# A hybrid encoder step on eight cores: the sample streams moved to the even cores, and gMLP work placed in the odd cores' opening

## The diff under test

- The sample leaves the odd cores. An even core takes 8 streams as a full supertile of 256 rows, number `SI = 3` of its row of 19. Its states are handled in two chunks of four streams (`ms.j`, `hu.j`, `shd` once per chunk), and it gets orders of its own (`SAM0`, `SAM1`). The bf16 states and the second gate matrix go through DRAM scratch.
- The row now ends with a prompt supertile, in the orders `FIN0`, `FIN1` and a five-step `END`.
- Odd cores: `part1(0)` and `part1(1)` are replaced by a written-out `START`, which holds both v chunks of supertile 0 and tiles 0 and 1 of its g and u; the later list skips what is already placed.
- Loads: `w_ada` and the nine projection blocks arrive as host-made blocks that are contiguous in each partition; the small constants are one load; the dt columns are a 128x128 load of their own, ahead of the blocks; a half of g or u waits for its own half; odd cores load v ahead of g.

```diff
-    return [(0, split, 2, 0), (split, FULL - split, 2 * split - FULL + 2, 256 * split)]
+    return [(0, split + 1, 2, 0, 1), (split, FULL - split, 2 * split - FULL + 2, 256 * split, 0)]
...
+ORDERS["tail"]["START"] = """
+rv.F.1 sq.F.1 xb.0.0 dt.0 xb.0.1 tp.0.0 xa.0.0 xs.F.1 dq.0 xb.0.2 sl.0.0 dp.0 cu.0 xa.0.1 ce.0 ev.F.1.0 tr.F.1.0 xa.0.2 tr.F.1.1 sq.M.0 tp.0.1 tp.0.2 rv.M.0 sl.0.1 xs.M.0 sl.0.2 ev.F.1.1 xb.0.3 tp.0.3 xa.0.3 xa.0.4 ev.M.0.0 xb.0.4 tr.M.0.0 tr.M.0.1 sl.0.3 tf.0.0 sl.0.4 xb.1.0 tf.0.1 xa.1.0 tp.0.4 ev.M.0.1 xd.0.0 hc.1 ws.1.0 tb.0 hd.0 ws.1.1 bt.0 tp.1.0 xd.0.1 xb.1.1 sq.F.2 ws.1.2 rv.F.2 sl.1.0 vs.0.0 dt.1 v.0.0 g.0.0 dq.1 tp.1.1 ms.0 xb.1.2 xs.F.2 xa.1.1 dp.1 cu.1 ws.1.3 vn.0.0 ce.1 hu.0 vs.0.1 v.0.1 xa.1.2 sl.1.1 ge.0.0 ev.F.2.0 tr.F.2.0 sl.1.2 tr.F.2.1 u.0.0 xa.1.3 vn.0.1 tp.1.2 ue.0.0 ev.F.2.1 xb.1.3 sl.1.3 xa.1.4 g.0.1 xb.1.4 tp.1.3 tp.1.4 ue.0.1 u.0.1 ge.0.1 sl.1.4
+""".split()
...
+ORDERS["head"]["FIN0"] = """
+hd lx tb bt o.0 tx o.1 em.0 mc cb o.2 sg.0 ew.0 mz o.3 sg.1 ew.1 zs ms hu em.1 oe ye.0 ym.0 m2 ye.1 ym.1
+""".split()
...
+ORDERS["head"]["SAM0"] = """
+tp.0 xb.0 lx xa.0 sl.0 tb bt o.0 tx o.1 em.0 mc xb.1 xa.1 tp.1 hc cb o.2 sg.0 ew.0 mz shd o.3 sg.1 ew.1 zs ms.0 hu.0
+tp.2 xb.2 ms.1 hu.1 xa.2 ms.2 hu.2 em.1 z.0 ms.3 hu.3 oe ye.0 ym.0 ze.0 gg m2 z.1 ze.1 ye.1 ym.1 sl.1 sl.2 gl
+""".split()
...
-        part1(0)
-        part1(1)
-        for step in (("sq", "M", 0), ("rv", "M", 0), ("xs", "M", 0), ("tr", "M", 0, 0), ("ev", "M", 0, 0),
-                     ("tr", "M", 0, 1), ("ev", "M", 0, 1)):
-            add(True, *step)
+        for token in orders["START"]:
+            kind, rest = entry(token)
+            add(True, kind, *rest)
...
-                    e.dma_start(out=wx[:, :, 0:512], in_=w_in_v[:, :, C_XBC:C_XBC + 512]).then_inc(d_wx[0], 16)
+                    load_block(wx, 0, B_X, d_wx[0])
...
+                    first, second = ((wv, B_V, d_wv), (wg, B_G, d_wg)) if nf else ((wg, B_G, d_wg), (wv, B_V, d_wv))
+                    for w_, blk, d_ in (first, second, (wu, B_U, d_wu)):
                         for hf in range(2):
-                            e.dma_start(out=w_[:, :, hf * 512:(hf + 1) * 512], in_=w_in_v[:, :, c_ + hf * 512:c_ + (hf + 1) * 512]
-                                        ).then_inc(d_, 16)
+                            load_block(w_, hf, blk + hf, d_[hf])
...
                         if N["dt"][step] == 1:
-                            e.wait_ge(d_wx[2], 16)
+                            e.wait_ge(d_wdt, 16)
...
+                    elif kind == "hu" and len(step) == 4:
+                        _, s, j, sq = step
+                        e.wait_ge(q_free, 2 * q_use[("ms", s, j, sq)])
+                        e.dma_start(out=ssms_o[4 * j + sq], in_=SH[sq][:]).then_inc(d_hs, 16)
```

More of the change, by code:

```diff
@@ new lines @@
+sg.1 ew.1 zs ms hu tp.2 xb.2 xa.2 em.1 z.0 oe ye.0 ym.0 ze.0 gg m2 z.1 ze.1 ye.1 ym.1 sl.1 sl.2 gl
+""".split()
+ORDERS["tail"]["HALF1"] = """
+hd tp.0 lx tb xb.0 tx bt xa.0 sl.0 o.0 o.1 em.0 mc cb xb.1 xa.1 tp.1 hc o.2 sg.0 mz ew.0 shd o.3 zs
+gl ms sg.1 ew.1 em.1 hu tp.2 xb.2 xa.2 z.0 oe sl.1 ye.0 ze.0 z.1 ze.1 ym.0 sl.2 m2 gg ye.1 ym.1
+""".split()
+ORDERS["tail"]["END"] = """
+o.-1.1.0 o.-1.1.1 o.-1.1.2 o.-1.1.3 oe.-1.1
+""".split()
+ORDERS["head"]["FIN0"] = """
+hd lx tb bt o.0 tx o.1 em.0 mc cb o.2 sg.0 ew.0 mz o.3 sg.1 ew.1 zs ms hu em.1 oe ye.0 ym.0 m2 ye.1 ym.1
@@ new lines @@
+""".split()
+ORDERS["head"]["FIN1"] = """
+hd lx tb tx bt o.0 o.1 em.0 mc cb o.2 sg.0 mz ew.0 o.3 zs ms sg.1 ew.1 em.1 hu oe ye.0 ym.0 m2 ye.1 ym.1
+""".split()
+ORDERS["tail"]["FIN0"] = """
+hd lx tb bt o.0 tx o.1 em.0 mc cb o.2 sg.0 ew.0 mz o.3 sg.1 ew.1 zs ms hu em.1 oe ye.0 ym.0 m2 ye.1 ym.1
+""".split()
+ORDERS["tail"]["FIN1"] = """
+hd lx tb tx bt o.0 o.1 em.0 mc cb o.2 sg.0 mz ew.0 o.3 zs ms sg.1 ew.1 em.1 hu oe ye.0 ym.0 m2 ye.1 ym.1
+""".split()
+ORDERS["head"]["SAM0"] = """
+tp.0 xb.0 lx xa.0 sl.0 tb bt o.0 tx o.1 em.0 mc xb.1 xa.1 tp.1 hc cb o.2 sg.0 ew.0 mz shd o.3 sg.1 ew.1 zs ms.0 hu.0
@@ L98, in __getitem__, with make_plan @@
         return self.at[step]
-def make_plan(nf, nm, LAG):
-    plan = []
+def make_plan(nf, nm, LAG, sm):
+    orders = ORDERS["tail" if nf else "head"]
+    plan, placed = [], set()
     with_dt = {k: k - LAG for k in range(LAG, 0)}
@@ L112, in f_ok @@
         return 0 <= s < nf
-    def m_ok(s):
-        return 0 <= s <= nm
     def add(ok, *step):
-        if ok:
+        if ok and step not in placed:
+            placed.add(step)
             plan.append(step)
[L121 to L223, removed]
@@ L229, in beside @@
     def beside(k0, m0):
-        for token in BESIDE:
+        for token in orders["BESIDE"]:
             kind, rest = entry(token)
@@ L249, in alone @@
         first = m == nm - 2
-        for token in ALONE:
+        for token in orders["ALONE"]:
             kind, rest = entry(token)
@@ L298, in make_plan @@
         with_dt[nf] = nm - 2
-        part1(nf)
+        for token in orders["MID"]:
+            kind, rest = entry(token)
+            if kind in ("sq", "rv", "xs", "tr", "ev"):
+                add(True, kind, "M", nm - 2 + rest[1], *rest[2:])
+            elif kind in ("g", "ge", "u", "ue", "v", "vs", "vn", "mx", "me"):
+                add(True, kind, nm - 2 + rest[0], *rest[1:])
+            else:
+                add(True, kind, nf + rest[0], *rest[1:])
         last_of_part1(nf + 1)
@@ L303, in make_plan @@
             for w in range(4):
-                add(True, "ws", k, w)
+                add(k or sm, "ws", k, w)
         for m in range(nm - 1):
@@ L310, in part2 @@
         a, b = i - 1, i - 2
-        cv = 1 <= i <= nm
-        zv = 1 <= i <= nm
         def conv(t, *what):
             for w in what:
-                add(cv and i < nm and not (i == 1 and t < 3), w, nf + i, t)
-        def sconv(*ts):
-            for t in ts:
-                add(i == nm, "xb", nf + nm, t)
-                add(i == nm, "xa", nf + nm, t)
-                add(i == nm, "tp", nf + nm, t)
-                if t:
-                    add(i == nm, "sl", nf + nm, t - 1)
+                add(i < nm and not (i == 1 and t < 3), w, nf + i, t)
         def half(j, c, t, order):
-            s_ = 0 <= a < nm or (a == nm and j == 0)
-            o_ = 0 <= c < nm or (c == nm and t == 0)
+            s_ = 0 <= a < nm
+            o_ = 0 <= c < nm
             p = 3 * j
-            nxt = (a, 1) if (j == 0 and a < nm) else (a + 1, 0)
-            zs_ = (2 * j, 2 * j + 1) if i < nm else (0, 1, 2, 3) if (i == nm and j == 0) else ()
+            nxt = (a, 1) if j == 0 else (a + 1, 0)
+            zs_ = (2 * j, 2 * j + 1) if i < nm else ()
             for token in order:
@@ L353, in half @@
                 elif kind == "m2":
-                    add(s_ and a < nm, "m2", *nxt)
+                    add(s_ and nxt[0] < nm, "m2", *nxt)
                 elif kind == "hc":
-                    add(j == 1 and i < nm, "hc", nf + i + 1)
+                    add(j == 1 and i + 1 < nm and not (sm and i + 1 in (SI, SI + 1)), "hc", nf + i + 1)
                 elif kind == "gg":
@@ L359, in half @@
                 elif kind == "gl":
-                    add(zv and j == 0, "gl", i)
+                    add(i < nm and j == 0, "gl", i)
                 elif kind in ("z", "ze"):
                     for z_ in zs_[1:] if n and kind == "z" else zs_[:1] if not n else ():
-                        add(zv, kind, i, z_)
+                        add(True, kind, i, z_)
                         if n:
-                            add(zv, "ze", i, z_)
-        add(i < nm, "hl", i + 1)
+                            add(True, "ze", i, z_)
+        add(sm and i == SI, "hc", nf + i + 1)
+        add(i < nm - 1, "hl", i + 1)
         add(i == 1, "gl", 0)
-        half(0, b, 1, HALF0)
-        half(1, a, 0, HALF1)
+        form = "FIN" if i == nm else "SAM" if sm and a == SI else "HALF"
+        half(0, b, 1, orders[form + "0"])
+        half(1, a, 0, orders[form + "1"])
     def tail():
-        for token in END:
+        for token in orders["END"]:
             kind, rest = entry(token)
@@ L392, in build @@
     nc = bass.Bass("TRN2", target_bir_lowering=False)
-    NMAX = max(nm for _, nm, _, _ in ROLES)
+    NMAX = max(nm for _, nm, _, _, _ in ROLES)
     def din(name, shape, dt=F32):
@@ L563, in build @@
         d_res, d_y = [sem("d_res0"), sem("d_res1")], [sem("d_y0"), sem("d_y1")]
-        d_sh = sem("d_sh")
-        d_shb, d_hs, d_out = (sem(x) for x in ("d_shb", "d_hs", "d_out"))
+        d_sh, d_gg, d_shs = sem("d_sh"), sem("d_gg"), sem("d_shs")
+        d_shb = sem("d_shb")
+        d_hs, d_out = sem("d_hs"), sem("d_out")
         minus_half, masks_bf, silu_c, exp_a, neg_a, zeroed = (
@@ L594, in build, with role, prompt_at, halo_no @@
         convp_done = sem("convp_done")
-        def role(nf, nm, LAG, base):
-            plan, with_dt = make_plan(nf, nm, LAG)
+        def role(nf, nm, LAG, base, sm):
+            plan, with_dt = make_plan(nf, nm, LAG, sm)
```

(115 more changed lines are left out.)

613 lines of the change are left out of this document (320 added, 293 removed).

## The program it belongs to

```python
h = rms_norm(x, g_pre) * (1 + scale[:, None]) + shift[:, None]
proj = h @ w_in
z, xbc, dt_raw, u, v, gt = jnp.split(proj, [i1, i2, i3, i4, i5], axis=-1)
xbc, conv_new = causal_conv(xbc, conv_prev, conv_w, conv_b)        # width 4, then silu
dt = jax.nn.softplus(dt_raw + dt_bias)
y, ssm_new = ssd_scan(xs, dt, a, bm, cm, ssm_prev)                 # 16 heads x 64, state 128
y = y + d_skip[:, None] * xs
ssd_out = y.reshape(bsz, L, SSD_WIDTH) * jax.nn.silu(z)
v_n = layer_norm(v, g_v, beta_v)                                   # also an output for the sample
gmlp_out = jax.nn.silu(gt) * u * gmlp_spatial(v_n, w_s, b_s)
mix = jnp.concatenate([ssd_out, gmlp_out], axis=-1) @ w_out
out = x + gate[:, None] * rms_norm(mix, g_post)
```

## Baseline

| | before |
|---|---|
| device time, median of 3 runs | 1456.35 us (1454.96 to 1456.65) |
| profiled execution, slowest core (5) | 1460.2 us |
| spans of the four even cores | 1400.3, 1402.9, 1404.3, 1404.4 us |
| spans of the four odd cores | 1453.6, 1455.2, 1460.2, 1451.7 us |
| core 5: TensorE busy | 1305.0 us (89%) |
| core 5: VectorE, ScalarE, GpSimd busy | 956.0, 831.7, 675.3 us |
| core 5: DMA | 136.41 MB, mean 93 GB/s |

### One profiled run, no edit

The page is one execution under the profiler, slowest core; times in us unless marked ns, Lnnn a source line. Parts: engine busy times, 40 slices in busy tenths (PEclk is TensorE's granted clock), DMA queues, the critical chain, the costliest instruction groups (busy, mean ns, idle before and its releaser), DMA issues.

```text
span 1460.2 us, 32455 instructions; the slowest of 8 cores (1400.3 to 1460.2 us)
## 1 busy us (share of the span) xinstructions
PE 1305.0 (89%) x11138; PEld 939.1 (64%) x11138; DVE 956.0 (65%) x1946; ACT 831.7 (57%) x1443; POOL 675.3 (46%) x499
## 2 busy tenths in 40 slices
PE   3856789998999899989999899999999999999875
PEld 1444565767677677767767666676667666677542
DVE  0155474777778678877875647777777777777643
ACT  1045463656676667567655456666656666667541
POOL 0221341534353443343422346666666666666564
PEclk9867799999999999999999989999999999999998
DMA  6998121433353222122302322222212212221123
GB/s 176 226 191 203 44 76 41 122 111 95 80 145 88 73 74 99 48 74 88 102 30 88 112 97 78 88 88 74 87 68 79 86 55 79 88 88 66 45 68 116
DMA packets 71497, 136.41 MB, mean 93 GB/s; under 512 B 9213, under 2 KB 44039, under 8 KB 71327
## 3 DMA queue, kind: packets, MB, share of 16 engines
q1 hardware_dynamic: 51935, 98.01, 19.9%
q0 software_dynamic: 19392, 36.21, 11.3%
HBM read 116.83 MB, written 34.19 MB: 103 GB/s over the span
## 4 chain that ended last, share of the span: by engine, by line
PE 74%; issue 6%; ACT 6%; DVE 5%; POOL 4%; DMA 3%; SPq 1%; ACTq 0%; DVEq 0%; POOLq 0%
PE psX L1078 19%; PE psG L1036 16%; PE psO L1279 14%; PE psO L1102 7%; POOL xs L879 2%; DMA wx<-w_in 2%; PE psG L1244 2%; PE psQ L1254 2%; PE psG L1049 2%; DVE acc L1624 2%; PE psG L1152 2%; ACT xs L1333 1%; PE psQ L1263 1%; ACT hT L1360 1%; PE psO L1004 1%
## 5 line engine op out<-in xcount | busy, mean ns | idle before, releaser
L1624 DVE SCALAR_TENSOR_TENSOR acc<-psX,smallc,acc 128x256 f32<-128x256 f32 (+1 forms) x1056 | 436.8, 473 | 153.4 <-ACT acc L1387 151.1
L1078 PE MATMUL psX<-hT,wx 128*128 128x259 bf16 (+1 forms) x2816 | 349.2, 278 | 11.5 <-DVE acc L1624 9.5
L1078 PEld LDWEIGHTS psX<-hT,wx 128*128 128x128 bf16 x2816 | 270.7, 99 | 69.6 <-issue 15.1
L1387 ACT ACTIVATE acc<-psX,smallc 128x256 f32<-128x256 f32 (+1 forms) x352 | 193.6, 562 | 156.5 <-PE psX L1078 155.5
L971 POOL TENSOR_TENSOR EW<-EW,mCBT 128x1024 bf16<-128x1024 bf16 x58 | 122.7, 2126 | 108.3 <-ACT EW L1523 108.2
L864 POOL TENSOR_TENSOR small<-small,smallc 128x2 f32<-128x2 f32 (+1 forms) x33 | 23.0, 697 | 286.8 <-DVE small L1564 286.8
L1036 PE MATMUL psG<-hM,wg 128*128 128x256 bf16 (+1 forms) x960 | 115.9, 276 | 11.5 <-ACT hT L1360 4.9
L1409 ACT ACTIVATE bufA<-acc 128x512 bf16<-128x512 f32 (+1 forms) x132 | 80.4, 623 | 78.3 <-DVE acc L1624 77.4
L1036 PE MATMUL psG<-hM,wu 128*128 128x256 bf16 (+1 forms) x960 | 111.1, 269 | 12.7 <-ACT hT L1360 8.4
L879 POOL TENSOR_TENSOR xs<-xin,small 128x1024 bf16<-128x1024 f32 x63 | 118.0, 1893 | 2.9
L1036 PE MATMUL psG<-hT,wz 128*128 128x256 bf16 (+1 forms) x960 | 111.6, 274 | 2.7 <-ACT EW L1523 2.7
(11 more groups left out here) (187 smaller groups left out, 2175.1 us busy)
## 6 DMA issues: line engine op xcount, KB each, us to landing
xin<-xq SPq DMA_DIRECT2D x64, 512.0 KB, 4.3
res<-xq SPq DMA_DIRECT2D x28, 512.0 KB, 4.8
yc<-res POOLq DMA_DIRECT2D x28, 512.0 KB, 3.0
ada<-w_ada SPq DMA_DIRECT2D x8, 1024.0 KB, 10.8
ht_scr<-hM SPq DMA_DIRECT2D x14, 512.0 KB, 2.8
gc_scr<-bufC SPq DMA_DIRECT2D x14, 512.0 KB, 3.1
hT<-ht_scr SPq DMA_DIRECT2D x14, 512.0 KB, 4.2
gC<-gc_scr SPq DMA_DIRECT2D x14, 512.0 KB, 3.6
```

Of the source, the lines that this page charges most:

```text
L1078: r = e.matmul(dst, lhsT=wx[:, kc, (2 * t + c) * 128:(2 * t + c + 1) * 128], rhs=hT[g % 2][:, kc, 4:132] if g == nf + nm else hT[g % 2][:, ...
L1387: e.activation(out=dst, in_=src, func=AF.Identity, scale=cw[:, i, 3:4], bias=cb[:, i:i + 1]).then_inc(acc_full, 1)
L1624: op = e.scalar_tensor_tensor(out=dst, in0=src, scalar=cw[:, i, k:k + 1], in1=dst, op0=ALU.mult, op1=ALU.add)
```

## Expected

TensorE was taken to bound both roles, with even cores becoming slowest: 1327 us of its work + 107 idle - 17 - 5 + 6 = 1418 us. The prediction was 1416 us, between 1398 and 1434.

## Measured

About level: a run takes 0.31% less time than it did.

The changed kernel takes 1453.02 us (median of 7 runs), the kernel before 1456.35; the ratio is 0.9969 with a 95% interval of 0.9956 to 0.9981. It is 0.3% faster: clear of the noise, but too little to be called faster at a threshold of 2%, where 1416 us (2.8% less) was forecast. One execution whose granted clock was 0.8 on one die (1690 us) is not in the ratio.

The account below looks back on a forecast made before the run.

Parts of the forecast that it names:

- The opening: Even cores' start: 17 us less idle time, from the dt columns' wait, part of the bias products' wait and larger weight-load packets.
- the wait of 13.5 us for the dt columns: TensorE's idle time on even cores: this wait should go, counted within the 17 us taken back.
- larger packets: Weight loads on even cores: counted as helping, within the 17 us of idle time taken back.
- The half supertile: TensorE's work moved from each odd core to its even neighbour: 33 us, half of an estimated 66 per supertile.
- forecast 6 us more: Even cores, around the sample's eight state updates: some 6 us of TensorE idle time come back.
- 5 less at the end: End of even cores: 5 us less; waits of 7.3 us leave, but the last scans lose the sample's convolution as filler.
- The odd cores: Core 5: 1460 less 33 of work, 12 in the opening and 8 for state updates at the end, giving 1407 us.
- 12 us of gaps: Odd cores' poorly filled opening: START's v, g and u matmuls, about 14 us, fill gaps; 12 us counted as gain.
- The rival named in the forecast: Sample's state traffic stalls every even core at its fourth supertile by 40 us or more, opening gains nothing: about 1465 us.

## Afterwards

### Why the prediction was wrong

The forecast was 1416 us, with the even cores as the slowest. Its order of the cores was right; the time was 1453.02, outside the range of 1398 to 1434, and in place of a clear gain there was one of 0.3%. The main cause: the change moved half a supertile's worth of sample from every odd core to every even one, which lengthened the row of an even core (core 0) by 47.5 us behind the opening where 34 were forecast, and the opening, where the forecast took 17 us back, gave nothing, because the large packets of the new weight layout held up the smaller loads that TensorE waited for. With the projection blocks read as rows of 2 KB again, and all else as changed, the kernel took 1425.82 us, 2.2% under the kernel before: 27 us were lost to that layout alone.

**The opening: forecast 17 us less on an even core, measured 2.3 us more on core 0 and 0.4 to 4.3 less on the other three.** This is the step that failed most, and it failed in its mechanism. The forecast counted the wait of 13.5 us for the dt columns as gone (it was), and counted larger packets as a gain. Core 0's trace shows that the matrices did land sooner: the second half of g landed 19.1 us after its issue, not 26.7. But TensorE stood at two bias products ahead of the first g, for 26.9 and 13.0 us where it had stood 11.4 and 3.8, since a load of 512 KB on the other queue took 25.8 us where it had taken 10.2. With rows of 2 KB that load took 10.7 us and the matmul of the dt columns came at 94.7 us, not 121.9; before the change it came at 119.6. So the rest of the change was worth 24.9 us in the opening, more than the forecast's 17, and the packets took 27.2 away. To put the masks behind the first products did not help (1453.97 us): the next small load, 4 KB, was then waited for 18.3 us.

**The half supertile: forecast 33 us, which is right only for prompt rows.** A plain supertile costs 65.0 us on core 0, by runs with nineteen and with eighteen of them and no sample, so half of one is 32.5. But the sample's half at the end of the row had cost that core 50.6 us: 41.2 of TensorE's busy time, not 33, and 9.4 of idle time. The forecast took half of TensorE's mean busy time for a supertile.

**What is special to the sample: forecast 6 us more, and 5 less at the end; measured 33.1 more as a supertile.** The scan of the sample's two chunks took 64.5 us where two plain ones take 41.2. TensorE, VectorE and GpSimd pass each state through one PSUM tile in turn: 13.3 us of TensorE's idle time lie there, and its granted clock was 0.84 and 0.89 in the two chunks, where TensorE had waits of 2.6 and 2.9 us between products. With the vector work of the updates cut to a sixteenth of its columns, the pair took 55.7 us, so the length of that work explains 8.8 of the 23.3 us; the rest is in part open. No engine waited for the loads and stores of the states there. In all, core 0 grew behind its opening by 65.0 + 33.1 - 50.6 = 47.5 us, where the forecast had 33 - 5 + 6 = 34. Of the 33 us by which the forecast missed on core 0 (1417.3 by its terms, 1450.1 measured), 19 are the opening's and 13.5 this one's. With rows of 2 KB core 0 took 1425.7 us, which is near the forecast, but in part by luck: the opening then gives 8 us more than forecast, and the stretch behind it takes 16 more.

**The odd cores: forecast 1407 us on core 5, measured 1400.9.** The sum was near, but not by its terms. The forecast had TensorE's work there fall by 33 us and its idle time by 20. Its busy time fell by 54.5 us (1304.97 to 1250.52) and its idle time by 5 (155.2 to 150.4). That the two errors cancel is luck. The opening order START was to fill 12 us of gaps. The stretch from 120 to 160 us is indeed busy 31.95 us, not 21.09; but core 5's first 200 us are busy 126.80 us, where they were 128.98, and 143.98 with rows of 2 KB: on these cores too the packets took the gain. From the first matmul of the output projection to the end, core 5 took 603.3 us before and 562.9 after. Up to that matmul the four odd cores won 4.8 to 18.9 us, in which the removal of the sample's part 1 is included, so that no gain of START is shown in the changed kernel; with rows of 2 KB that matmul comes another 20 us earlier on core 5 (818.0 us, not 838.0). None of it shows in the kernel's time, as these cores end some 50 us ahead of the others. It did matter that work left them, since they were the slowest.

**The rival named in the forecast** (stalls of 40 us or more on the state traffic and an opening that gains nothing, 1465 us) had its second half right and its first wrong: the surcharge was 33.1 us, and in the scan of the sample the engines waited for each other and not for a load or store.

### What to carry to other kernels

When work moves between cores, price it where it stood and where it goes, by leaving it out and by putting a plain unit in its place: here half a unit cost 50.6 us and a whole plain one 65.0, so half of the mean per unit (33) misled by nearly 18 us. When a bulk load is given longer rows, look at the small loads that run beside it and at who waits for them: the bulk can land sooner and the kernel start later. And when a step in order is moved out of the way of a late load, ask which late load stands next; the cure lay with the queue, not with the order.

### What the runs showed of the hardware that was not expected

- How long one queue's packets are decides how fast the other queue gets through. With packets of 0.70 us on the converting queue, a load of 512 KB on the other took 25.8 us, and a row of 4 KB, issued behind another load of 512 KB, was waited for 13.0 us; with packets of 0.12 us the load took 10.7 us and the row was waited for 3.5 us, with the converting queue at 84 and 86% of the engines. While several loads of the other queue were outstanding, the two moved packet for packet (195 to 193 with long ones, 294 to 293 with short ones); with one of 512 KB outstanding most of the time the short ones went 1106 to 196, and why is open.
- The long rows made the bulk itself faster by a fifth only: 4.20 MB against 3.49 MB of it in the same 30 us.
- All eight cores felt it: with the short rows their spans fell by 19.3 to 32.6 us, an odd core's from 1399.1 to 1379.8 us (core 1), an even core's from 1450.1 to 1425.7 (core 0).
